# The first adaLN modulation of a two-layer trunk, formed on TensorE instead of VectorE

### What is the reference?

```python
for l in range(DEPTH):
    mod = (jax.nn.silu(c) @ ada_w[l] + ada_b[l])[:, None, :]      # (1024) @ (1024, 6144)
    sh1, sc1, g1, sh2, sc2, g2 = jnp.split(mod, 6, axis=-1)
    h = rmsnorm(x, norm_g[l, 0]) * (1 + sc1) + sh1
    y = even_mixer(h, ...) if l % 2 == 0 else odd_mixer(h, ...)   # attention / gated linear attention
    x = x + (1 + g1) * rmsnorm(y, norm_g[l, 1])
    h = rmsnorm(x, norm_g[l, 2]) * (1 + sc2) + sh2
    x = x + (1 + g2) * rmsnorm(swiglu(h, ...), norm_g[l, 3])
```

### Which lines change?

TensorE multiplies each 128x128 block of the modulation's weights directly by a column of silu(c), as the loads land, pair of feature tiles by pair of feature tiles; VectorE adds up the four partial results of a group. The weighted sums on VectorE and their turning by a column of ones go. Half 1 of x is loaded after the weights of the first two units instead of among the modulation's weights; its squares are formed between the `write_h` of half 0, and its mean is formed inside the first unit, after the fourth and the sixth feature tile.

```diff
@@ SyncE: loads
             for g in range(2):
                 for u in range(0, KB, 2):
-                    if (g, u) in ((0, 4), (1, 4)):
-                        sp.dma_start(x[:, :, g * HALF:(g + 1) * HALF], x_in[:, :, g * HALF:(g + 1) * HALF]).then_inc(s_x[g], 16)
+                    if (g, u) == (0, 4):
+                        sp.dma_start(x[:, :, 0:HALF], x_in[:, :, 0:HALF]).then_inc(s_x[0], 16)
...
             def attention():
                 raw(0)
                 raw(1)
+                sp.dma_start(x[:, :, HALF:S], x_in[:, :, HALF:S]).then_inc(s_x[1], 16)
@@ TensorE: unit
                     if mid and k == 4:
                         mean(*mid)
+                    if parts and k in (4, 6):
+                        mean(0, 0, 1, k // 2 - 2)
@@ TensorE: start
-            mean(0, 0, 0)
-            pe.wait_ge(first_sum, 1)
+            pe.wait_ge(cs_done, 1)
             for g in range(2):
-                if g:
-                    mean(0, 0, 1, 0)
-                    pe.wait_ge(acc_done, 1)
-                for m in range(KB):
-                    mm = pe.matmul(bank(6)[:, g * 8 + m:g * 8 + m + 1], acc_first[:, g, m * P:(m + 1) * P], ones[:, 0:1], start=True, stop=True)
-            mm.then_inc(ada_mm, 1)
-            mean(0, 0, 1, 1)
+                for i in range(4):
+                    pe.wait_ge(ada_big[4 * g + i], 16)
+                    out = bank(4, 8) if (g, i) == (1, 3) else bank(6)[:, 16 * i + 8 * g:16 * i + 8 * g + 8]
+                    for m in range(KB):
+                        for k in (2 * i, 2 * i + 1):
+                            mm = pe.matmul(out[:, m:m + 1], ada_first[:, g, k, m * P:(m + 1) * P], cs[:, k:k + 1],
+                                           start=k % 2 == 0, stop=k % 2 == 1)
+                    mm.then_inc(first_mm, 1)
+                if g == 0:
+                    mean(0, 0, 0)
@@ ScalarE: start
             root(0, 0, 0)
-            first_square(1, 0, 4)
-            first_square(1, 4, 4)
             hi_u(0)
             hi_u(1)
             a.wait_ge(mod_done, 1)
             for half in range(2):
                 for k in range(KB):
                     write_h(k, None, -1, (0, 0, half))
-                    if half == 0 and k == 2:
+                    if half == 0 and 0 < k < 5:
+                        first_square(1, 2 * k - 2, 2)
+                    if half == 0 and k == KB - 1:
                         root(0, 0, 1)
@@ VectorE: columns (the first call)
-                    v.tensor_tensor(mod[:, here], bank(5 if n else 6, w), ada_b[:, here], ALU.add)
+                    v.wait_ge(first_mm, 7)
+                    for i in range(4):
+                        c = 8 if i == 3 else 16
+                        v.tensor_tensor(mod[:, 0:c], bank(6)[:, 16 * i:16 * i + c], (mod if i else ada_b)[:, 0:c], ALU.add)
+                        v.drain()
+                    v.wait_ge(first_mm, 8)
+                    v.tensor_tensor(mod[:, 8:16], bank(4, 8), mod[:, 8:16], ALU.add)
@@ VectorE: start
-            v.wait_ge(cs_done, 1)
-            for g in range(2):
-                for k in range(KB):
-                    v.wait_ge(ada_big[4 * g + k // 2], 16)
-                    if k == 0:
-                        v.tensor_scalar(acc_first[:, g, :], ada_first[:, g, k, :], cs[:, k:k + 1], None, ALU.mult)
-                    else:
-                        v.scalar_tensor_tensor(acc_first[:, g, :], ada_first[:, g, k, :], cs[:, k:k + 1], acc_first[:, g, :],
-                                               ALU.mult, ALU.add)
...
+            v.sem_inc(acc_done, 1)
+            rstd(0, 0, 0)
             columns(0, 0, 2)
```

More of the change, by code:

```diff
@@ L117, in trunk_kernel @@
         ada_first = arena[:, 0:16384].rearrange("p (g u n) -> p g u n", g=2, u=KB)
-        acc_first = arena[:, 16384:18432].rearrange("p (g n) -> p g n", g=2)
         lamv, mask_f = arena[:, 18432:18688], arena[:, 18688:19712]
@@ L192, in trunk_kernel @@
         s_const, s_x = sem("consts_loaded"), [sem("x_loaded0"), sem("x_loaded1")]
-        ada_big, first_sum = [sem(f"ada_first{i}") for i in range(8)], sem("first_group_summed")
+        ada_big, first_mm = [sem(f"ada_first{i}") for i in range(8)], sem("first_modulation")
         raw_full = [sem("raw_full0"), sem("raw_full1")]
@@ L804, in _, with unit @@
             pe.sem_inc(pv_done, 1)
-            def unit(use, s, b, job=None, high=h_hi, low=h_lo, y_new=False, done=unit_used, mid=None):
+            def unit(use, s, b, job=None, high=h_hi, low=h_lo, y_new=False, done=unit_used, mid=None, parts=False):
                 pe.wait_ge(hi_done, use + 1)
@@ L834, in chunk @@
                         pe.wait_ge(v_out, v_count(before))
-                unit(u, u % 2, chunk_bank(c), half if c in (0, 2) else None, hh[half], hl[half], done=ch_done)
+                unit(u, u % 2, chunk_bank(c), half if c in (0, 2) else None, hh[half], hl[half], done=ch_done, parts=c == 0)
             def two_pairs(use, tiles, i, job, down_before=None):
@@ L1303, in first_square @@
                 if half:
-                    a.wait_ge(first_sum, 1)
+                    a.wait_ge(first_mm, 4)
                 op = a.activation((y3, sq1)[half][:, k0:k0 + n, :], x[:, k0:k0 + n, half * HALF:(half + 1) * HALF], ACT.Square)
-                op.then_inc(sq_first, 1)
+                if (k0 + n) % 4 == 0:
+                    op.then_inc(sq_first, 1)
             def squares(layer, kind, half, first=0, last=KB):
@@ L1992, in columns @@
             def columns(n, first, groups):
-                v.wait_ge(ada_mm, n + 1)
+                if n:
+                    v.wait_ge(ada_mm, n)
                 w = 8 * groups
@@ L2004, in columns @@
                     v.tensor_tensor(mod[:, here], mod[:, here], ada_b[:, here], ALU.add)
-                else:
-                    v.tensor_tensor(mod[:, here], bank(5 if n else 6, w), ada_b[:, here], ALU.add)
+                elif n:
+                    v.tensor_tensor(mod[:, here], bank(5, w), ada_b[:, here], ALU.add)
+                else:
+                    v.wait_ge(first_mm, 7)
[5 more added lines that the diff above has]
+                    v.tensor_tensor(mod[:, 8:16], bank(4, 8), mod[:, 8:16], ALU.add)
                 v.drain()
@@ L2047, in ada_step @@
                     if e:
-                        v.wait_ge(ada_mm, e // 8 + 1)
+                        v.wait_ge(ada_mm, e // 8)
                     v.tensor_scalar(acc_one, ada_two[:, e % 2, :], cs[:, 0:1], None, ALU.mult).then_inc(ada_used, 1)
```

### Where does the old version spend its time?

One profiled execution on the slowest core, in us unless ns is written; L12 is line 12 of the kernel. 1 busy time (PEld: TensorE's weight loads), 2 busy tenths in 40 slices (PEclk: granted clock), 3 DMA queues, 4 the chain that ended last, 5 costly groups with the idle time before them and its releaser, 6 DMA issues.

```text
span 2694.6 us, 33892 instructions
## 1 busy us (share of the span) xinstructions
PE 2535.7 (94%) x12152; PEld 2071.4 (77%) x12152; DVE 1367.2 (51%) x1877; ACT 1078.5 (40%) x1837; POOL 1152.2 (43%) x648
## 2 busy tenths in 40 slices
PE   5999999998999999999999998898999999999996
PEld 3777777777788888788887777776778888788885
DVE  6566664551564333554457546667366332355145
ACT  3454544443543333334333335556455333233222
POOL 0111111012557777344444433444565777544443
PEclk8999999999999999999999999999999999999998
DMA  6233332233233212443535732213223222343333
GB/s 261 71 102 102 111 101 94 87 125 141 94 112 100 86 67 75 153 135 94 167 114 181 280 110 71 70 47 125 78 94 115 89 71 86 106 140 115 116 133 109
DMA packets 106886, 305.14 MB, mean 113 GB/s; under 512 B 11456, under 2 KB 11776, under 8 KB 106752
## 3 DMA queue, kind: packets, MB, share of 16 engines
q1 hardware_dynamic: 106752, 303.40, 33.5%
HBM read 262.46 MB, written 40.89 MB: 113 GB/s over the span
## 4 chain that ended last, share of the span: by engine, by line
PE 60%; issue 17%; POOL 7%; DVE 6%; ACT 3%; DVEq 2%; DMA 2%; POOLq 2%; SPq 1%; ACTq 0%
PE ps L819 8%; PE ps L823 8%; PE ps L820 8%; PE ps L1183 5%; PE ps L1186 5%; PE ps L1182 5%; POOL w_lo L694 5%; PE ps L967 3%; PE ps L1213 3%; PE ps L1216 3%; PE ps L1210 3%; PE ps L933 2%; PE ps L1036 2%; PE ps L954 2%; DVEq L2220 2%
## 5 line engine op out<-in xcount | busy, mean ns | idle before, releaser
L694 POOL TENSOR_TENSOR w_lo<-w_raw,w_hi 128x1024 fp32r<-128x1024 f32 x258 | 636.6, 2471 | 1338.5 <-ACT w_hi L1281 578.7
L819 PE MATMUL ps<-h_hi,w_hi 128*128 128x512 f32 x1288 | 519.5, 403 | 20.6 <-DVE h_lo L1824 7.3
L820 PE MATMUL ps<-h_lo,w_hi 128*128 128x512 f32 x1288 | 508.6, 395 | 0.0
L1281 ACT ACTIVATE w_hi<-w_raw 128x1024 fp32r<-128x1024 f32 x178 | 188.3, 1058 | 441.2 <-PE ps L1216 287.2
L823 PE MATMUL ps<-h_hi,w_lo 128*128 128x512 f32 x1288 | 319.3, 390 | 0.0
L1892 DVE TENSOR_TENSOR a_lo<-arena,a_hi 128x512 fp32r<-128x512 f32 x88 | 207.0, 2353 | 217.8 <-ACT a_hi L1749 217.8
L819 PEld LDWEIGHTS ps<-h_hi,w_hi 128*128 128x128 f32 x1288 | 245.4, 191 | 88.8 <-issue 14.8
L820 PEld LDWEIGHTS ps<-h_lo,w_hi 128*128 128x128 f32 x1288 | 245.8, 191 | 51.3 <-issue 2.4
L823 PEld LDWEIGHTS ps<-h_hi,w_lo 128*128 128x128 f32 x1288 | 242.7, 188 | 50.5
L1183 PE MATMUL ps<-comb,w_hi 128*128 128x512 f32 x560 | 218.2, 390 | 0.0
L1182 PE MATMUL ps<-comb,w_hi 128*128 128x512 f32 x560 | 218.0, 389 | 0.0
(11 more groups left out here) (263 smaller groups left out, 4247.5 us busy)
## 6 DMA issues: line engine op xcount, KB each, us to landing
w_raw<-weights SPq DMA_DIRECT2D x286, 512.0 KB, 3.6
arena<-ada_w SPq DMA_DIRECT2D x80, 512.0 KB, 3.6
arena<-act_d SPq DMA_DIRECT2D x72, 256.0 KB, 3.7
act_d<-ybuf SPq DMA_DIRECT2D x56, 256.0 KB, 2.2
arena<-ada_w SPq DMA_DIRECT2D x8, 1024.0 KB, 15.1
x<-xT SPq DMA_DIRECT2D x4, 2048.0 KB, 13.6
glr<-weights SPq DMA_DIRECT2D x14, 512.0 KB, 3.5
rinv<-weights SPq DMA_DIRECT2D x28, 256.0 KB, 4.1
```

The costliest lines, as they stand in the source:

```text
L694: pool.tensor_tensor(w_lo[:, s, :], w_raw[:, s, :], w_hi[:, s, :].bitcast(f32), ALU.subtract).then_inc(lo_done, 1)
L819: pe.matmul(bank(b), w, high[:, k, :], start=k == 0, stop=False)
L820: pe.matmul(bank(b), w, low[:, k, :], start=False, stop=False)
L1281: a.activation(w_hi[:, slot, :], w_raw[:, slot, :], ACT.Copy).then_inc(hi_done, 1)
```

### How long did it take before?

| | |
|---|---|
| median of 3 runs | 2693.93 us (2692.32 to 2698.69) |
| the profiled execution's own time | 2696.61 us |
| its span in the profile | 2694.6 us |
| granted TensorE clock, mean over the span | 0.982 |
| busy over the span: TensorE, VectorE, ScalarE, GpSimd | 94%, 51%, 40%, 43% |
| loaded and stored, mean over the span | 113 GB/s |

### What was predicted before the run?

It took TensorE's 256 one-column passes, much of them at half rate, to bound the stretch up to the first modulation. 29 + 6 - 2 = 33 us, all on the path, gave 2727 us, 8 in 10 between 2703 and 2738.

### Faster or slower?

Change in run time: +1.3%.

| | before | after |
|---|---|---|
| median, four runs each | 2694.8 us (2692.32 to 2698.69) | 2731.99 us (2730.38 to 2733.06) |
| span of the profiled execution | 2694.6 us | 2731.2 us |
| granted TensorE clock, mean over the span | 0.982 | 0.974 |

The changed kernel is slower: ratio 1.0131, 95% interval 1.0116 to 1.0145, so about 35 us of 2694.8.

The account below looks back on a forecast made before the run.

Parts of the forecast that it names:

- The passes become the bound: Up to the first modulation: TensorE's 256 passes instead of 32, 29.4 us at full clock, replace VectorE and the loads as bound.
- Half clock: In the modulation's passes: one-column passes hardly stream anything, so much of the 256 runs at half rate, some 51 us in all.
- 5 us of full rate behind the mean: In the modulation's passes after the mean of half 0: about 5 us of them go at full rate.
- a stretch of the kernel before (50 to 60 us): Evidence for half rate: this stretch, said to be busier than the one-column passes, was granted only 0.54.
- The forecast's best case: Up to the modulation: passes from about 10 us on, with half 0's mean between them, end at 50 us at best.
- the 14 it gave: Whole kernel with full rate throughout: about 14 us of loss remain, 2708 us.
- The modulation 29 us late: At the end of the passes: modulation ready near 73 us instead of 44.3, 29 us late.
- its own terms (10 + 51 + 10): Up to the modulation: start at about 10 us, some 51 us of passes, 10.18 us for half 0's mean.
- Half 1 later, plus 6: Inside the first unit: half 1's squares (3.7 us) and mean (3.68 us per eight passes) precede its reciprocal; adds 6 us.
- VectorE's stall behind GpSimd, minus 2: Behind the modulation: VectorE's 2 us stall behind GpSimd goes away, taking 2 us off the loss.
- net forecast of +4: Behind the modulation: 6 us added for half 1 less 2 us for VectorE's stall.
- The strongest way to end not slower: Up to the modulation: passes keep up with loads, modulation at 37 us, 7 us gained outweigh the later mean; 2692 us.

### Why was the prediction right?

It said 2727 us (2703 to 2738), slower with chance 0.90. The time was 2731.99 us against 2694.8 us, ratio 1.0131. The mechanism was right; that the sum came within 5 us of the time is partly luck, as the points below show.

The main cause: forming the first modulation directly from its weights gives TensorE 256 one-column passes, each behind its own load of 128x128 weights, where it had 32; they are the chain from the first load on, and most of them run at half clock. They took 27.44 + 22.67 = 50.1 us, with the mean square of half 0 of x, its first 512 tokens, between them (8.87 us), and the modulation came at 69.4 us instead of 44.3. With this part of the change alone, half 1 of x (the other 512 tokens) handled as before, the kernel was already slower by a ratio of 1.0117.

Point by point:

- **The passes become the bound.** The forecast took the count from the code and the price from the trace of before (16 passes in 1.84 us): 29.4 us at full clock, so slower even in the best case. Right: TensorE waited for the first load at 10.7 us and for none after it. That the last weights landed earlier, at 34.8 us instead of 39.5, was worth nothing.
- **Half clock.** The forecast expected about 51 us of passes, since one column per weight load hardly streams anything; measured 50.1. At 54 to 69.4 us the granted clock was 0.50 and a pass took 0.21 us. The forecast's 5 us of full rate behind the mean stood on no row; it was 5.1. It leaned on a stretch of the kernel before (50 to 60 us) that was granted 0.54 and called it busier, but TensorE was busy there for 8.85 of 10 us and under the passes for 15.38 of 15.40, so that held for the columns alone; what bears the half rate out is the trace of the changed kernel itself. With 128 equal moving columns instead of one, the same weights and the same number of passes, a pass took 0.113 us at a granted clock of 1.00, and the ratio fell to 1.0044. So about 23 of the 35 us are the clock. What is left there is the count, the order and half 1 later: the modulation is still 5.8 us late (50.15 us against 44.37 for VectorE's read of it). The forecast's best case, passes that end at 50 us at full clock, was right (50.1); but from there its own terms (6 us late, plus 4 behind) make 10 us of loss at full rate and not the 14 it gave; with 128 moving columns 12 were measured (ratio 1.0044).
- **The modulation 29 us late.** Too much: 25.0 us. The sum took 10.18 us for the mean of half 0, what it took as TensorE's first work; between the passes it took 8.87. It also put the end near 73 us, though its own terms (10 + 51 + 10) gave 71.
- **Half 1 later, plus 6; VectorE's stall behind GpSimd, minus 2.** From the modulation to the reciprocal that half 1 of x waits for, it took 13.8 us before and 19.5 us after, and 19.4 with half 1 moved and the sums left on VectorE. This already contains the stall's end (2.6 us from modulation to first normalized tile before, 0.6 after), so the later squares and mean of half 1 cost 7.8 us rather than 6. The net forecast of +4 came out at +5.8.
- **Not forecast:** the clock fell again at about 103 us, under the products of half 1's first unit, where TensorE had waited for VectorE tile by tile; the unit's last eight products took 3.62 us instead of 2.00, and with the rest it made 2.1 us.

Sum at ScalarE's table load before the first softmax, the end of this stretch: 25.0 + 5.8 + 2.1 = 32.9 of the 33.3 us seen there, against a forecast of 33. The terms that were too small and too large cancelled, which is luck. Where the rest up to the 37 us between the medians comes from stays open; the interval of the ratio, 31 to 39 us, holds both.

The strongest way to end not slower was that the passes keep up with the loads. Even at full clock they do not: each of the eight loads is good for 32 passes, 32 x 0.113 = 3.6 us, 29 us in all, with the mean of half 0 between them. With 128 moving columns TensorE did wait once more for a load, 1.36 us, since half 0 of x is loaded in between; yet the last weights had landed at 34.9 us and the passes ended at 50.1.

Moving half 1 alone, with the sums left on VectorE, was slower too (ratio 1.0031). There GpSimd's work on the first units' weights, now loaded earlier, met VectorE's last four sums, which took 9.44 us instead of 5.36, and the modulation came 4.2 us later. In the full change VectorE has no sums and this cost does not arise, so the two parts do not add (29.2 and 9.9 us alone at that table load, 33.3 together).

The Trainium skill, "TensorE: Matmul & The Clock Gate", section "Part 1: The HAM clock gate", says that the half-rate state is the default and that activity releases it. The traces agree that the start is slow (0.214 us per pass in the first group). They also hold a stretch in which weight loads and one-column passes kept TensorE busy for 15.38 of 15.40 us and it stayed at 0.50.

### What carries over to other kernels?

A matrix-vector product with the matrix as the stationary operand costs one weight load per 128x128 block and pass; count these before moving such sums off VectorE, and price them at half clock, where some 210 of the 256 passes ran here. If TensorE must do it, streaming more columns per weight load, even useless ones, was faster here by some 20 us than streaming one. Loads that land earlier help only if the engine that consumes them was waiting for them, and they can set another engine (here GpSimd) running beside the one that ends the chain, which slows it.

### What did the runs show of the hardware?

- A busy TensorE is not a warm one. Behind the mean of half 0 the clock was 1.00 for about 5 us of one-column passes, then 0.50 for the remaining 17 us, without one idle stretch.
- The spacing of the passes goes with that clock, 0.113 us at full and 0.214 at half; the weight loads were busy all along (15.29 of 15.40 us at half). The Trainium skill, "TensorE: Matmul & The Clock Gate", section "LDWEIGHTS (loading the stationary operand)", gives columns / 1.2 ns for such a load, which is 107 ns for 128 columns as an estimate. The spacing agrees at full clock only; a single load, which overlaps its neighbours, is recorded with 192 ns at full clock and 333 at half.
- 128 moving columns cost no more than one at full clock: 0.113 us against 0.115 in the kernel before. The weight loads were busy for 14.22 of the 14.40 us there, which fits columns that pass beside the next load; no run takes the two apart.
- A granted clock of 1.00 at the start of a trace need not be one. In the changed kernel's trace the record of the granted clock has its first entry at 41.6 us, inside the mean of half 0, where it goes to 1.00; a window ahead of the first entry shows 1.00 as well. The window of the first group shows 1.00, yet its passes take 27.44/128 = 0.214 us, the same as those at a recorded 0.50:

```profile
10.70:38.10 27.40, 27.40 (x129) 27.40 (x129) 0.15 (x1) 4.99 (x3) 0.00 (x0) 1.00 1.03 404
```

  With 128 moving columns the first entry is at 14.66 us, and the passes change pace there, from 3.58/17 = 0.21 us to 5.44/49 = 0.11. At the start of a kernel durations are the better witness:

```profile
11.07:14.66 3.59, 3.58 (x17) 3.59 (x18) 0.00 (x0) 0.00 (x0) 0.00 (x0) 1.00 1.03 401
14.66:20.10 5.44, 5.44 (x49) 5.32 (x48) 0.00 (x0) 1.14 (x1) 0.00 (x0) 1.00 1.05 398
```

- VectorE and GpSimd slow each other: VectorE's four sums averaged 2305 ns beside GpSimd's two low parts, against 5.36/4 = 1.34 us in the kernel before, and GpSimd's two averaged 2832 ns, against 2354 in the changed kernel, where VectorE sums nothing. Listing of groups in the kernel with half 1 late alone, 34 to 46 us (busy us, mean ns, idle before):

```profile
L2292 DVE SCALAR_TENSOR_TENSOR arena<-arena,cs 128x1024 f32<-128x1024 f32 x4 | 9.2, 2305 | 0.3
L695 POOL TENSOR_TENSOR w_lo<-w_raw,w_hi 128x1024 fp32r<-128x1024 f32 x2 | 5.6, 2832 | 36.4 <-ACT w_hi L1288 36.4
```

The Trainium skill, "SBUF — State Buffer", section "SBUF: two separate sides", says that these two engines share a pair of ports which one of them holds for a whole instruction while the other waits. One after another these six instructions would take about 10.1 us, an estimate from 5.36 us in the kernel before and 2 x 2.35 in the changed one; VectorE's four took 9.44. These rows nearly fit the page; no run here took the port away to prove it.
